# A hybrid trunk step on eight cores: key norms by head, decays taken early and kept in place, products last, the third x tile one unit later

## The chip, the cores and the metric

The kernel runs on the 8 cores of one Trainium2 chip. Each core computes one eighth of the prompt's output rows and one of the 8 samples; nothing is exchanged between cores. The time is device microseconds of the slowest core. An engine is named as the profile has it: PE (TensorE), DVE (VectorE), ACT (ScalarE), POOL (GpSimd), SP (SyncE, which issues every DMA).

## The reference, cut to what matters

One layer in float32: RMSNorm, one input projection into x, y (RG-LRU branch) and q, k, v, z (gated delta branch), an output projection, and a SwiGLU feed-forward.

```python
hn = rmsnorm(x, norm1); proj = hn @ w_in
xr, yr, qkv_raw, z, rest = split(proj)
xc, _ = causal_conv(xr, ...)                    # 4 taps
h = rglru(xc, ...)                              # gates, then a scan over time
q, k, v = split(silu(causal_conv(qkv_raw)))     # k, q divided by their norm, by head
beta, g = sigmoid(b_raw), -exp(A_log) * softplus(a_raw + dt_bias)
decay = exp(gc_i - gc_j); kkt = (k*beta) @ k.T * decay
A = I + strict_lower(kkt);  u, w = solve(A, [v*beta, k*beta*exp(gc)])
for each chunk: v_new = u - w S; o = q_dec S + (q k^T * decay) v_new; S = S*g_last + k_tail^T v_new
x = x + [gelu(y)*h, rmsnorm(o)*silu(z)] @ w_out
x = x + (silu(hf @ w_gate) * (hf @ w_up)) @ w_down;  y = rmsnorm(x, final_norm)
```

## The kernel before, in words

A core holds 1,032 tokens as columns: up to 1,024 of the prompt and 8 of its sample. The weights come in units of 1,024 x 128.

**Big tiles.** Units 0 to 11 (`BIG`) are the key, value and x tiles, over all columns. PE contracts each as 3 groups of 344 columns x 8 rows of the weight x 3 matmuls (`contract`, `mm3`, L136 to L138): the weight is split into a high part (`high_part`, a copy by ACT) and a low part (`low_part`, a subtraction by POOL in `split`, but for the first three units), and the input likewise. Six banks of PSUM hold two units in turn; banks 6 and 7 are for all the rest. After a unit, DVE scales its columns out of PSUM (`evacuate`, L1358, L1360), POOL puts in the sample's history (`history`) and keeps the last rows (`keep_state`), ACT makes the first tap (`first_tap`), DVE the other three (`convolve`, L1369), ACT the silu for keys and values. Each engine's order is written out by hand as a list of calls; semaphores make the waits.

**x tiles.** The x tiles are units 2, 5, 7 and 11. The gates of the first three are multiplied two units after the tile (`GATE_TILES`, L693), ACT makes the tanh and the decay (`gate_tanh`, `gate_decay`), DVE the recurrence in 8 steps (`recur`, three whole passes, four small ones and a scan). The last tile's gates are in the chunk loop (`GATES_IN`).

**Preparation of the keys.** For each of 9 chunks c (8 of 128 tokens, one of 8): POOL makes rows of log decays in one of two buffers (`decay_rows`, L1807), PE sums them (`decay`, L661), ACT takes the exp back into the buffer (`exp_decay`, L1062), PE turns the keys of all four heads (`turn_stat`, L671), ACT squares and sums them (`square_keys`, L1073), POOL makes the scale of the chunk (`key_scale`, L1815 to L1819), PE multiplies keys with keys (`products`, L678), DVE weighs the product with scale and decay (`weigh`, L1380) into `uu`. These steps alternate on banks 6 and 7 and are woven into PE's contractions from unit 5 on, one chunk to a group of a unit (`PREP`). `sum_decays` (L644) stands in unit 5.

**Inversion.** SP stores 32 x 32 diagonal blocks of `uu` and loads them as `acomp`. Their inverses are made in 31 steps of two operations (`eliminate`, L435 and L438): rows below `SPLIT` = 6 on DVE, the others on POOL. They are stored and loaded again as `d_all`, and DVE turns them (`turn_blocks`).

**Small tiles and the chunk loop.** Units 12 to 23 (y, q, z) are multiplied for 140 columns (`small_tile`, L736). The loop over t = 1 to 7 and its tail do, for each chunk, the rest of the inverse by blocks (`block_rows` L767, `substitute` L782, `take`, `keep_below`, `first_rows`), the key-state product (`key_state`, L794), the right side (`right_side`, L1521), the solve (`solve`, L806), the state's change and update (`state_change` L817, `update_state` L1530), and turns of keys and values (`turn`, L742). The sample's chunk, number 0, is woven into t = 4 to 7. `turn_keys(1)` waits for the evacuation of unit 10, `block_rows(1)` for that of unit 11 and for the turned blocks. Then come the output projection (L873), the feed-forward (L966) and its down projection (L983).

Of the kernel before, what the change touches and what calls it, by code (L numbers as in the profile page):

```python
# [50 lines left out]
SPLIT = 6  # L51


BIG = [("k", 0), ("k", 1), ("x", 0), ("k", 2), ("k", 3), ("x", 1), ("v", 0), ("x", 2), ("v", 1), ("v", 2),
# [11 lines left out]
BY_VECTOR = (2,)  # L66
# [28 lines left out]


def way(u):

    return 0 if u in BY_VECTOR else 1


def nth(u):

    return sum(way(v) == way(u) for v in range(2, u + 1))
# [36 lines left out]
def build(nc, i, o, scratch):  # L141
# [32 lines left out]
    xtmp_low = junk[:, :, :].rearrange("p h m -> p (h m)")  # L174
# [18 lines left out]
    eg = [A(f"eg{s}", [P, H, P]) for s in range(2)]  # L193
    acomp, xt = A("acomp", [P, BL, BL]), A("xt", [P, BL, BL])
    xtmp = A("xtmp", [P, max(SPLIT, 8) * (BL - max(SPLIT, 8))])
# [10 lines left out]
    E = Plan(nc, solve_at + 2 * 4 * H * P)  # L206
# [3 lines left out]
    for at, n in ((ring_at, 8), (ht_at, 8), (kv_at, 4), (kv_at + (4 * H * WC + 31) // 32 * 32, 4), (early_at, 4)):  # L210
# [39 lines left out]
    hi_done, lo_done = [S(f"hi_done{s}") for s in range(2)], [S(f"lo_done{s}") for s in range(2)]  # L250
# [14 lines left out]
    a_out, a_in, a8_in, sol, sol_low, sol8 = (  # L265
        S(n) for n in ("a_out", "a_in", "a8_in", "sol", "sol_low", "sol8"))
# [25 lines left out]
    PREP = 3 * 5 + 2  # L292
# [3 lines left out]
    GATES_IN = {2: ((0, 0), (0, 1), (1, 0)), 3: ((1, 1), (2, 0), (2, 1))}  # L296
# [6 lines left out]
    turned_at = {t: n for n, t in enumerate((1, 2, 3, 4, 5, 0, 6, 7, 8))}  # L303
    solved_at = {t: n for n, t in enumerate((1, 2, 3, 4, 5, 0, 6, 7, 8))}
    carried_at = {t: n for n, t in enumerate((1, 2, 3, 4, 5, 6, 7, 0, 8))}
    SOL, SOL_LOW, SOL8 = 2 + 2 * (BL - 1), 2 * (BL - 1 - SPLIT), 2 + 2 * (LS - 1)
# [41 lines left out]

    def key_cols(c):
        return slice(c * P, (c + 1) * P) if c < NC else slice(S0, S0 + LS)  # L350
# [26 lines left out]
    def weights(t):  # L377
        return eg[(NC - 1) % 2] if t else es
# [25 lines left out]
    def low_part(eng, u):  # L404

        w_raw, w_hi, w_lo = raw_part(eng, u)
        eng.wait_ge(hi_done[way(u)], nth(u))
        eng.tensor_tensor(w_lo, w_raw, f32(w_hi), ALU.subtract).then_inc(lo_done[way(u)], 1)  # L408
# [39 lines left out]
    with nc.Block() as block:  # L448
# [3 lines left out]
        def _(eng):  # L452
# [62 lines left out]
            eng.wait_ge(sol_low, SOL_LOW)  # L515
# [52 lines left out]
        def _(eng):  # L568
            def unit_ready(u):
                if u < NBIG:  # L570
                    eng.wait_ge(hi_done[way(u)], nth(u))
                    eng.wait_ge(lo_done[way(u)], nth(u))
                else:
                    eng.wait_ge(p_in[(u - NBIG) % LANES], 16 * arrivals(u))
# [63 lines left out]
            def sum_decays():  # L638

                eng.wait_ge(prefix, 2)  # L640
                n, full = NC * H, MT * H
                gp = g[:, 0:NC, :].rearrange("p c h -> p (c h)")
                for q, m in enumerate((tle, ugt, ones)):
                    eng.matmul(psum[:, 7, q * full:q * full + n], m, gp, start=True, stop=True)  # L644
                for q, m in enumerate((tle, ugt)):
                    eng.matmul(psum[0:LS, 7, q * full + n:(q + 1) * full], m[0:LS, 0:LS], g[0:LS, NC, :],
                               start=True, stop=True)
                eng.matmul(psum[:, 7, 2 * full + n:3 * full], ones[0:LS, :], g[0:LS, NC, :],
                           start=True, stop=True).then_inc(decays, 1)

            def decay(c):

                eng.wait_ge(gr_done, c + 1)
                if c == 0:
                    eng.wait_ge(graw_done, 1)
                if c == 1:
                    eng.wait_ge(dec_done, 1)
                if c >= 2:
                    eng.wait_ge(u_done, c - 1)
                if c < NC:  # L660
                    mm = eng.matmul(four(6 + c % 2), ugt, eg[c % 2][:, :, :], start=True, stop=True)  # L661
# [4 lines left out]
            def turn_stat(c):  # L666
                n = rows_of(c)
                eng.wait_ge(e_exp, c + 1)
                eng.wait_ge(silu_done, H)
                for h in range(H):  # L670
                    mm = eng.transpose(psum[0:n, 6 + c % 2, h * P:(h + 1) * P], kk[:, h, key_cols(c)], ident)  # L671
                mm.then_inc(ktr, 1)

            def products(c):
                n = rows_of(c)
                eng.wait_ge(sqk, c + 1)
                for h in range(H):
                    mm = eng.matmul(psum[0:n, 6 + c % 2, h * P:h * P + n], kk[:, h, key_cols(c)], kk[:, h, key_cols(c)],  # L678
# [17 lines left out]
            for u in range(2, NBIG):  # L696
                unit_ready(u)
                eng.wait_ge(evac_done, u - 1)
                for n in range(3):
                    at = 3 * u + n - PREP  # L700
                    for f in range(KT):
                        if (u, n, f) == (2, 1, 4):
                            turn_gates()
                        if (u, n, f) == (5, 0, 4):
                            sum_decays()
                        if (u, n, f) == (5, 1, 0):
                            decay(0)
                        if 0 <= at < MT and f == 0:
                            turn_stat(at)
                        if 0 <= at < MT and f == 4:  # L710
                            products(at)
                        if 0 <= at < MT - 1 and f == 6:
                            decay(at + 1)
# [180 lines left out]
            for t in range(1, NC):  # L894
# [7 lines left out]
                if t == 4:  # L902
                    turn_keys(0)
                if t == 5:
                    key_state(0)
                if t == 6:
                    turn_queries(0)
                if t == 7:
                    key_query(0)
# [7 lines left out]
                if t == 4:  # L917
                    turn_values(0)
                if t == 6:
# [5 lines left out]
                if t == 5:  # L925
                    solve(0)
                if t == 7:
                    inside(0)
# [5 lines left out]
            query_state(NC)  # L934
            inside(NC)
# [59 lines left out]
        def _(eng):  # L995
            def high_part(u):
                w_raw, w_hi, _ = raw_part(eng, u)
                eng.activation(w_hi, w_raw, ACT.Copy).then_inc(hi_done[way(u)], 1)  # L998
# [60 lines left out]
            def exp_decay(c):  # L1059
                eng.wait_ge(d_mm, c + 1)  # L1060
                if c < NC:
                    ins = eng.activation(eg[c % 2][:, :, :], four(6 + c % 2), ACT.Exp)  # L1062
# [4 lines left out]
            def square_keys(c):  # L1067
                n = rows_of(c)
                eng.wait_ge(ktr, c + 1)
                if c:  # L1070
                    eng.wait_ge(sqk, c)
                for h in range(H):
                    ins = eng.activation(junk[0:n, h, :], psum[0:n, 6 + c % 2, h * P:(h + 1) * P], ACT.Square,  # L1073
                                         accum_out=ssk[0:n, c, h:h + 1])
# [42 lines left out]
            def scale_of_values():  # L1117

                eng.wait_ge(ksc, MT)
# [3 lines left out]
            def exp_sums():  # L1123
# [3 lines left out]
                               psum[:, 7, 0:3 * full].rearrange("p (q n) -> p q n", n=full)[:, :, 0:n], ACT.Exp)  # L1127
                eng.activation(edec[0:LS, 0:2, NC, :],
                               psum[0:LS, 7, 0:2 * full].rearrange("p (q n) -> p q n", n=full)[:, :, n:], ACT.Exp)
                eng.activation(edec[:, 2, NC, :], psum[:, 7, 2 * full + n:3 * full], ACT.Exp).then_inc(dec_done, 1)  # L1130


            first_tap(2)
            high_part(5)
            silu(0)
            silu(1)

# [5 lines left out]
            gate_decay(0, 0, 1)  # L1143

            first_tap(4)
            exp_sums()
            high_part(7)
            exp_decay(0)
            silu(3)
            silu(4)  # L1150
            square_keys(0)
            exp_decay(1)

            square_keys(1)
            exp_decay(2)
            high_part(8)
            first_tap(5)
            square_keys(2)
            exp_decay(3)
            square_keys(3)  # L1160
            exp_decay(4)

# [883 lines left out]
```

## Time and profile before

| what | us |
|---|---|
| median of 3 runs | 464.62 (463.59 to 490.78) |
| the profiled execution's own time | 464.64 |
| its span on the slowest core (core 7) | 462.6 |
| spans of the 8 cores | 459.2 to 462.6 |
| PE busy | 425.5 (92%) |
| DVE, ACT, POOL busy | 245.2, 156.1, 146.1 |
| units 3 to 11 | about 64 to 210 |
| small tiles, then chunk loop and tail | 214 to 317 |
| output projection and feed-forward | 317 to 456 |

Busy time of an engine is the sum of its instructions; a wait is idle time ahead of an instruction, put down to what released it. The granted clock is a share of 2.4 GHz: 0.50 is 1.2 GHz.

### The profile page before, as it was taken

Reading aid. Unit: us, or ns where it says so; the run is one execution under the profiler, and the core shown is the slowest. Engines: PE = TensorE matmul, PEld = TensorE weight load, DVE = VectorE, ACT = ScalarE, POOL = GpSimd, SP = SyncE. Lnnn points to the kernel's source line nnn. Section 1 sums busy time; section 2 is a strip of 40 time slices with the busy share of each in tenths; the row PEclk is TensorE's granted clock in tenths of the full one; section 3 lists DMA queues with packets and bytes.
Section 4 is the critical chain, followed back from the end, with each engine's and each line's share of the span. In section 5 each row is a group of like instructions: output and inputs, shape, how many; then the busy total and the mean of one; then the engine's idle time right before and its main releaser. Section 6 shows DMA issues by size and latency. Waiting matters only on the chain.

```text
span 462.6 us, 7978 instructions; the slowest of 8 cores (459.2 to 462.6 us)
## 1 busy us (share of the span) xinstructions
PE 425.5 (92%) x3160; PEld 402.2 (87%) x3160; DVE 245.2 (53%) x456; ACT 156.1 (34%) x323; POOL 146.1 (32%) x241
## 2 busy tenths in 40 slices
PE   0999999999899959996998999989999999999993
PEld 0997899988787949996997898889999999999993
DVE  1891762485626879999678788965121111110002
ACT  3861552783257325231321364222310000021110
POOL 1302568234843779882224323322000000000000
PEclk9999989999999979997998999989999999999997
DMA  7852011001020312224850594069998898900001
GB/s 194 263 183 92 0 47 47 25 22 52 6 64 0 64 46 94 91 92 155 211 204 1 151 280 170 3 238 349 301 309 317 272 305 282 287 26 0 1 1 48
DMA packets 29252, 61.23 MB, mean 132 GB/s; under 512 B 12448, under 2 KB 14752, under 8 KB 29216
## 3 DMA queue, kind: packets, MB, share of 16 engines
q1 hardware_dynamic: 29216, 60.73, 41.8%
q8 instruction: 25, 0.41, 0.4%
q14 instruction: 11, 0.09, 0.1%
HBM read 58.53 MB, written 2.19 MB: 131 GB/s over the span
## 4 chain that ended last, share of the span: by engine, by line
PE 66%; DVE 15%; issue 6%; ACT 5%; POOL 5%; DMA 2%; POOLq 0%; DVEq 0%; SPq 0%; ACTq 0%
PE psum L966 18%; PE psum L983 9%; PE psum L736 5%; PE psum L136 5%; PE psum L137 5%; PE psum L138 5%; DVE xt L438 3%; PE psum L873 3%; DVE xtmp L435 2%; PE psum L693 2%; PE psum L782 2%; PE psum L742 2%; PE psum L794 2%; PE psum L767 2%; DMA xs<-in_x_t 2%
## 5 line engine op out<-in xcount | busy, mean ns | idle before, releaser
L136 PE MATMUL psum<-ht,w_hi 128*128 128x344 f32 x288 | 102.9, 357 | 11.8 <-DVE w_lo L1324 11.8
L137 PE MATMUL psum<-ht,w_hi 128*128 128x344 f32 x288 | 94.1, 327 | 0.0
L138 PE MATMUL psum<-ht,w_lo 128*128 128x344 f32 x288 | 93.8, 326 | 0.0
L966 PE MATMUL psum<-hfs,plain 128*128 128x136 f32 x704 | 81.9, 279 | 0.0
L966 PEld LDWEIGHTS psum<-hfs,plain 128*128 128x128 f32 x704 | 81.7, 190 | 0.0
L136 PEld LDWEIGHTS psum<-ht,w_hi 128*128 128x128 f32 x288 | 56.0, 194 | 15.2 <-issue 13.9
L137 PEld LDWEIGHTS psum<-ht,w_hi 128*128 128x128 f32 x288 | 56.0, 195 | 3.3 <-issue 2.2
L138 PEld LDWEIGHTS psum<-ht,w_lo 128*128 128x128 f32 x288 | 55.9, 194 | 0.0
L1701 DVE TENSOR_TENSOR gu<-psum,rs_own 128x272 f32<-128x272 f32 x22 | 9.7, 442 | 63.4 <-PE psum L966 63.4
L983 PE MATMUL psum<-hh,plain 128*128 128x136 f32 x352 | 42.1, 279 | 0.0
L983 PEld LDWEIGHTS psum<-hh,plain 128*128 128x128 f32 x352 | 41.4, 190 | 0.0
L408 POOL TENSOR_TENSOR w_lo<-w_raw,w_hi 128x1024 fp32r<-128x1024 f32 x9 | 23.8, 2649 | 23.8 <-ACT w_hi L998 23.8
L1301 ACT ACTIVATE sg<-gu 128x136 f32<-128x136 f32 x22 | 7.0, 317 | 71.8 <-DVE gu L1701 71.8
L1677 DVE TENSOR_TENSOR xo<-xo,psum 128x136 f32<-128x136 f32 x16 | 4.7, 295 | 47.1 <-PE psum L983 39.2
L736 PE MATMUL psum<-xq,plain 128*128 128x140 f32 x192 | 26.3, 297 | 0.0
L445 POOL TENSOR_TENSOR uu<-cst,d_all 128x512 f32<-128x512 f32 x8 | 10.4, 1294 | 48.4 <-PE psum L767 48.4
L736 PEld LDWEIGHTS psum<-xq,plain 128*128 128x128 f32 x192 | 25.4, 204 | 0.0
L1358 DVE TENSOR_TENSOR raw<-psum,rs_b 128x344 f32<-128x344 f32 (+1 forms) x36 | 16.6, 502 | 14.8 <-PE psum L138 11.2
L693 PE MATMUL psum<-rb_xc,rg_w 128*128 128x346 f32 (+1 forms) x48 | 18.8, 497 | 5.1 <-DVE rb_xc L1369 5.1
L1369 DVE SCALAR_TENSOR_TENSOR rb_xc<-raw,conv_w,rb_xc 128x1035 f32<-128x1035 f32 x12 | 20.3, 1695 | 3.9 <-ACT rb_xc L1050 3.7
L1369 DVE SCALAR_TENSOR_TENSOR kk<-raw,conv_w,kk 128x1035 f32<-128x1035 f32 x12 | 16.8, 1402 | 10.3 <-ACT kk L1053 10.0
L1380 DVE SCALAR_TENSOR_TENSOR uu<-psum,kscale,eg 128x128 f32<-128x128 f32 x32 | 9.0, 344 | 21.8 <-POOL kscale L1819 12.7
(247 smaller groups left out, 721.3 us busy)
## 6 DMA issues: line engine op xcount, KB each, us to landing
plain<-in_w SPq DMA_DIRECT2D x86, 512.0 KB, 6.5
w_raw<-in_w SPq DMA_DIRECT2D x10, 512.0 KB, 4.0
xs<-in_x_t SPq DMA_DIRECT2D x8, 516.0 KB, 7.6
w_raw<-in_w SPq DMA_DIRECT2D x2, 384.0 KB, 9.1
xo<-in_x_t SPq DMA_DIRECT2D x1, 544.0 KB, 10.4
out_y<-hf SPq DMA_DIRECT2D x2, 272.0 KB, 2.7
rg_w<-in_rg_w SPq DMA_DIRECT2D x1, 512.0 KB, 5.4
scratch_a<-uu SPq DMA_DIRECT2D x32, 16.0 KB
```

Source lines behind the costliest of these rows:

```text
L136: pe.matmul(out, w_hi, x_hi, start=start, stop=False)
L137: pe.matmul(out, w_hi, x_lo, start=False, stop=False)
L138: return pe.matmul(out, w_lo, x_hi, start=False, stop=stop)
L408: eng.tensor_tensor(w_lo, w_raw, f32(w_hi), ALU.subtract).then_inc(lo_done[way(u)], 1)
L438: eng.tensor_tensor(x[:, r0:r1, j + 1:], x[:, r0:r1, j + 1:], part, ALU.subtract).then_inc(sem, 1)
L693: eng.matmul(psum[:, gate_bank(j, n, q), 0:m], rg_w[:, j, q, :], rb_xc[:, a:a + m], start=True, stop=True).then_inc(gate_mm, 1)
L736: mm = eng.matmul(small_bank(u), plain[home(u)][:, f, :], xq[:, f, :], start=f == 0, stop=f == KT - 1)
L873: mm = eng.matmul(bank(b, P, NO), plain[home(u)][:, f, :], mixs[f], start=f == 0, stop=f == KT - 1)
L966: mm = eng.matmul(bank(2 * (f % 2) + q, P, NO), plain[home(u)][:, d, :], hfs[:, d, :], start=d == 0, stop=d == KT - 1)
L983: mm = eng.matmul(bank(4 + d % 2, P, NO), plain[home(u)][:, n % KT, :], hh[:, f, :], start=f == 0, stop=f == FT - 1)
L1358: eng.tensor_tensor(row[:, HIST + a:HIST + e], big_bank(u, n)[:, 0:e - a], rs_b[:, a:e], ALU.mult)
L1369: eng.scalar_tensor_tensor(out=dst, in0=raw[u % 2][:, q:q + WC], scalar=taps(u, q), in1=dst, op0=ALU.mult, op1=ALU.add).then_inc(conv, 1)
```

## The change

- `BIG`: x tile 2 becomes unit 8 instead of 7, value head 1 unit 7. `GATES_IN` moves the last x tile's gates from t = 2, 3 to t = 3, 4; the sample's chunk is woven in one step later, its `key_query` and `inside` after the loop's last substitution and after `query_state(8)`.
- The norms are taken by head: 12 turns (`turn_stat(k)`: head k // 3, chunks of part k % 3), the first six in unit 3, each followed by `square_keys(k)`. The scales of all chunks are made at once by DVE (`key_scales`), with a reciprocal.
- The decays of chunk c are written by POOL into `uu[:, c]`, all nine in a row, summed by PE in units 3 and 4, and their exp stays in `uu`; one buffer `eg` is left for the last chunk.
- The products stand in units 6 and 7, four rows of three matmuls apart. `sum_decays` stands in unit 7, in bank 6.
- Low parts from unit 3 on are made by DVE. `evacuate` takes the first two groups in one instruction. The inversion is DVE's alone, 31 steps on all rows. The recurrence of x tile 2 goes from the inversion's place to the head of the chunk loop.

```diff
-SPLIT = 6
+BIG = [..., ("v", 0), ("v", 1), ("x", 2), ("v", 2),
...
+    TURNS = 3 * H
+    FIRST_TURNS = 6
+    TURN_AT = {24 * 3 + 2 * k: k for k in range(6)} | {124: 6, 127: 7, 130: 8, 142: 9, 144: 10, 146: 11}
+    DECAY_AT = {88: 0, 90: 1, 92: 2, 93: 3, 95: 4, 112: 5, 114: 6, 116: 7, 118: 8}
+    GRAM_AT = {152 + 4 * c: c for c in range(MT)}
+    SUMS_AT = 188
-    GATES_IN = {2: ((0, 0), (0, 1), (1, 0)), 3: ((1, 1), (2, 0), (2, 1))}
+    GATES_IN = {3: ((0, 0), (0, 1), (1, 0)), 4: ((1, 1), (2, 0), (2, 1))}
...
+            def turn_stat(k):
+                h = k // 3
+                eng.wait_ge(silu_done, h + 1)
+                if k == 0:
+                    eng.wait_ge(graw_done, 1)
+                elif k in (FIRST_TURNS, FIRST_TURNS + 1):
+                    eng.wait_ge(e_exp, NC + k - FIRST_TURNS)
+                elif k > 1:
+                    eng.wait_ge(sqk, k - 1)
+                for c in chunks_of(k):
+                    at = c % 4 * P
+                    mm = eng.transpose(psum[0:rows_of(c), turn_bank(k), at:at + P], kk[:, h, key_cols(c)], ident)
+                mm.then_inc(ktr, 1)
...
             def products(c):
-                eng.wait_ge(sqk, c + 1)
+                if c < 2:
+                    eng.wait_ge(sqk, TURNS - 1 + c)
+                else:
+                    eng.wait_ge(u_done, c - 1)
...
+                        at = 3 * KT * u + KT * n + f
+                        if at in TURN_AT:
+                            turn_stat(TURN_AT[at])
+                        if at in DECAY_AT:
+                            decay(DECAY_AT[at])
+                        if at in GRAM_AT:
+                            products(GRAM_AT[at])
+                        if at == SUMS_AT:
                             sum_decays()
```

The new order on ACT from the fifth high part on:

```python
silu(0); silu(1); high_part(5); first_tap(2)
for k in range(FIRST_TURNS): square_keys(k)
for c in range(5): exp_decay(c)
gate_tanh(0, 0); first_tap(3); gate_tanh(0, 1); gate_tanh(0, 2); high_part(6)
gate_decay(0, 0); exp_decay(5); exp_decay(6); first_tap(4); exp_decay(7); exp_decay(8)
gate_decay(0, 1); high_part(7); silu(3)
for k in range(6, 9): square_keys(k)
silu(4)
for k in range(9, TURNS): square_keys(k)
first_tap(5); high_part(8); first_tap(6); gate_tanh(1, 0); gate_tanh(1, 1); high_part(9)
gate_tanh(1, 2); gate_decay(1, 0); exp_sums(); gate_decay(1, 1); scale_of_values()
high_part(10); silu(6); first_tap(7); high_part(11); first_tap(8); silu(7)
```

and on DVE:

```python
convolve(1); low_part(3); reciprocal; low_part(4); evacuate(2); convolve(2); low_part(5)
evacuate(3); convolve(3); low_part(6); evacuate(4); convolve(4); low_part(7); recur(0, all)
evacuate(5); convolve(5, 1); key_scales(); weigh(0); convolve(5, 2); weigh(1); convolve(5, 3)
weigh(2); low_part(8); weigh(3); evacuate(6); weigh(4); convolve(6, 1); weigh(5)
convolve(6, 2); weigh(6); convolve(6, 3); weigh(7); low_part(9); weigh(8); evacuate(7)
recur(1, 0, 1, 2); low_part(10); recur(1, 3 to 7); convolve(7); evacuate(8); convolve(8); low_part(11)
eliminations(0, 8); evacuate(9); eliminations(8, 24); evacuate(10); eliminations(24, 31)
convolve(9); evacuate(11); convolve(10)
# head of the loop: recur(2, 0, 1, 2) before turn_blocks(1) and right_side(1)
# t = 1: recur(2, 3 to 7) before update_state(1); t = 2: convolve(11, 1, 2) before, (11, 3) after update_state(2)
# t = 5: recur(3, 0); t = 6: recur(3, 1); t = 7: recur(3, 2 to 7) before first_rows(8), old_part(0) after the update
```

## Rows read from the trace of the kernel before

**Rows 1.** Stretches of core 7: length; busy us (instructions) by engine; clock; DMA
```profile
58.50:211.00 152.50, 142.24 (x850) 130.74 (x848) 103.54 (x171) 71.79 (x149) 95.66 (x164) 0.97 0.16 49
...
240.00:318.00 78.00, 73.41 (x631) 66.12 (x631) 61.82 (x137) 25.01 (x67) 24.51 (x40) 0.96 0.46 151
```

**Rows 2.** Waits of PE: engine, line, releaser: us in total, times, longest
```profile
PE psum L693 <- DVE rb_xc L1369: 5.1, 1, 5.1
PE psum L742 <- DVE raw L1360: 4.3, 1, 4.3
...
PE psum L794 <- DVE st L1530: 1.6, 1, 1.6
PE psum L661 <- POOL eg L1807: 1.5, 2, 0.8
PE psum L678 <- ACT junk L1073: 1.4, 2, 0.9
...
PE psum L671 <- ACT eg L1062: 0.6, 1, 0.6
```

**Rows 3.** Short stretches after PE's waits; the clock is third from the right
```profile
172.00:174.00 2.00, 2.00 (x6) 1.52 (x6) 0.77 (x3) 1.69 (x2) 1.42 (x6) 0.50 0.17 27
...
218.00:220.00 2.00, 2.00 (x15) 2.00 (x15) 1.97 (x2) 0.90 (x1) 1.05 (x1) 0.80 0.39 63
...
246.00:248.00 2.00, 2.00 (x12) 2.00 (x11) 1.99 (x6) 0.27 (x1) 0.00 (x0) 0.53 0.00 0
```

**Rows 4.** Timeline of PE in unit 5: start us, us, engine, line, operation
```profile
99.71 0.32 PE L137 MATMUL psum<-ht,w_hi 128*128 128x344 f32 x1
99.86 0.32 PE L138 MATMUL psum<-ht,w_lo 128*128 128x344 f32 x1
```

**Rows 5.** Timelines of ACT (90 to 99 us) and of DVE's evacuation 4
```profile
90.53 0.51 DVE L1358 TENSOR_TENSOR raw<-psum,rs_b 128x336 f32<-128x336 f32 x1 [3.27 <-PE psum L138]
90.95 0.16 DVE L1360 TENSOR_TENSOR raw<-psum,rs_b 128x8 f32<-128x8 f32 x1
...
90.54 1.28 ACT L1100 ACT_TABLE_LOAD   x1
91.84 1.07 ACT L1100 ACTIVATE rb_t<-rb_t 128x1035 f32<-128x1035 f32 x1
92.81 1.15 ACT L1053 ACTIVATE kk<-raw,conv_w 128x1035 f32<-128x1035 f32 x1
...
95.53 1.04 ACT L998 ACTIVATE w_hi<-w_raw 128x1024 fp32r<-128x1024 f32 x1
96.47 0.57 ACT L1062 ACTIVATE eg<-psum 128x512 f32<-128x512 f32 x1
...
98.36 1.07 ACT L1057 ACTIVATE kk<-kk 128x1035 f32<-128x1035 f32 x1
```

**Rows 6.** Low parts by engine: duration ns min/median/max, first and last start
```profile
L408 POOL TENSOR_TENSOR w_lo<-w_raw,w_hi x9: 2370/2406/3502, 50.8 to 177.6; 128x1024 fp32r<-128x1024 f32 x9
...
L408 DVE TENSOR_TENSOR w_lo<-w_raw,w_hi x1: 1219/1219/1219, 32.7 to 32.7; 128x1024 fp32r<-128x1024 f32 x1
```

**Rows 7.** Timeline of DVE, operations of the inversion; POOL's own ended at 207.4
```profile
183.84 0.51 DVE L435 TENSOR_TENSOR xtmp<-xt,acomp 128x156 f32<-128x156 f32 x1
...
207.52 0.23 DVE L435 TENSOR_TENSOR xtmp<-xt,acomp 128x66 f32<-128x66 f32 x1
...
212.20 0.17 DVE L435 TENSOR_TENSOR xtmp<-xt,acomp 128x6 f32<-128x6 f32 x1
```

**Rows 8.** Timeline of DVE: two recurrence steps, the copy for solve 1, a tap
```profile
102.61 1.24 DVE L1403 TENSOR_TENSOR rb_xc<-rb_i,rb_t 128x1035 f32<-128x1035 f32 x1
...
104.61 2.31 DVE L1413 TENSOR_TENSOR_SCAN rb_i<-rb_r,rb_xc 128x1035 f32<-128x1035 f32 x1
...
235.55 0.40 DVE L1515 COPY rhs<-vp 128x512 f32<-128x512 f32 x1
...
242.82 1.30 DVE L1369 SCALAR_TENSOR_TENSOR rb_xc<-raw,conv_w,rb_xc 128x1035 f32<-128x1035 f32 x1
```

**Rows 9.** Timeline of PE: solve 1 and the sample's inside product
```profile
236.79 1.08 PE L806 MATMUL psum<-rhs,uu 128*128 128x128 f32 x8
...
302.46 1.04 PE L852 MATMUL psum<-z_new_s,es 8*8 8x128 f32 x8
```

More of the change, by code:

```diff
@@ L94, in arrivals @@
     return (u - NBIG) // LANES + 1
[L97 to L104, printed above, removed]
 class Plan:
@@ L192, in build @@
     solve_at = A.at
-    eg = [A(f"eg{s}", [P, H, P]) for s in range(2)]
+    eg = A("eg", [P, H, P])
     acomp, xt = A("acomp", [P, BL, BL]), A("xt", [P, BL, BL])
-    xtmp = A("xtmp", [P, max(SPLIT, 8) * (BL - max(SPLIT, 8))])
     ht_at = A.at
@@ L249, in build @@
     w_in, p_in = [S(f"w_in{s}") for s in range(NA)], [S(f"p_in{s}") for s in range(LANES)]
-    hi_done, lo_done = [S(f"hi_done{s}") for s in range(2)], [S(f"lo_done{s}") for s in range(2)]
+    hi_done, lo_done = S("hi_done"), S("lo_done")
     first_hi, first_lo = [S(f"first_hi{s}") for s in range(2)], [S(f"first_lo{s}") for s in range(2)]
@@ L347, in toks, with chunks_of, turn_bank @@
         return slice(m * P, m * P + rows_of(m))
+    def chunks_of(k):
+        part = k % 3
+        return range(4 * part, min(4 * part + 4, MT))
+    def turn_bank(k):
+        return 6 + k % 2 if k < FIRST_TURNS else 7 - k % 2
     def key_cols(c):
@@ L377, in weights @@
     def weights(t):
-        return eg[(NC - 1) % 2] if t else es
+        return eg if t else es
     def state(t):
@@ L664, in decay @@
                 mm.then_inc(d_mm, 1)
[L666 to L672, printed above, removed]
             def products(c):
                 n = rows_of(c)
-                eng.wait_ge(sqk, c + 1)
+                if c < 2:
+                    eng.wait_ge(sqk, TURNS - 1 + c)
+                else:
+                    eng.wait_ge(u_done, c - 1)
                 for h in range(H):
-                    mm = eng.matmul(psum[0:n, 6 + c % 2, h * P:h * P + n], kk[:, h, key_cols(c)], kk[:, h, key_cols(c)],
+                    mm = eng.matmul(psum[0:n, 7 - c % 2, h * P:h * P + n], kk[:, h, key_cols(c)], kk[:, h, key_cols(c)],
                                     start=True, stop=True)
@@ L934, in _ @@
             query_state(NC)
+            inside(0)
             inside(NC)
@@ L1065, in exp_decay, with square_keys @@
                 ins.then_inc(e_exp, 1)
[L1067 to L1074, printed above, removed]
+            def square_keys(k):
+                eng.wait_ge(ktr, k + 1)
+                if k:
+                    eng.wait_ge(sqk, k)
+                for c in chunks_of(k):
+                    n, h = rows_of(c), k // 3
+                    ins = eng.activation(junk[0:n, c % 4, :], psum[0:n, turn_bank(k), c % 4 * P:c % 4 * P + P],
+                                         ACT.Square, accum_out=ssk[0:n, c, h:h + 1])
                 ins.then_inc(sqk, 1)
@@ L1370, in convolve, with key_scales @@
                                              op0=ALU.mult, op1=ALU.add).then_inc(conv, 1)
+            def key_scales():
+                eng.wait_ge(sqk, TURNS)
+                eng.wait_ge(beta_done, 1)
+                full, last = (slice(0, P), slice(0, NC)), (slice(0, LS), slice(NC, MT))
+                for q, c in (full, last):
+                    ins = eng.tensor_scalar(kvar[q, c, :], ssk[q, c, :], EPS, None, ALU.add)
+                ins.then_inc(small, 1)
+                eng.wait_ge(small, 1)
+                for q, c in (full, last):
+                    ins = eng.reciprocal(kscale[q, c, :], kvar[q, c, :])
+                ins.then_inc(small, 1)
+                eng.wait_ge(small, 2)
+                for q, c in (full, last):
+                    ins = eng.tensor_tensor(kscale[q, c, :], kscale[q, c, :], beta[q, c, :], ALU.mult)
+                ins.then_inc(ksc, 1)
+                eng.wait_ge(ksc, 1)
             def weigh(c):
@@ L1877, in _ @@
             ins.then_inc(tables, 1)
[L1879 to L1898 removed]
+            eng.wait_ge(u_done, MT)
+            eng.tensor_tensor(es[:, :, :], es[:, :, :], over(tle[0:LS, 0:LS], LS), ALU.mult).then_inc(masked[0], 1)
+            finish_rg(1)
+            rows_beside(9)
+            rows_beside(10)
+            rows_beside(11)
             def turned_blocks(t):
```

315 lines of the change are left out of this document (135 added, 180 removed).

## The prediction, made before the changed kernel was run

> **What bounds the kernel now.** I read the totals by stretch first, then the waits of TensorE, then its clock, and last the order of time on each engine. TensorE is busy in 142 of the 152 us of the big tiles and in 73 of the 78 us of the chunk loop [rows 1]. It is the bound nearly everywhere, and a change that leaves its arithmetic alone can win only its idle time and the time at the lower clock.
>
> The waits [rows 2] say where that idle time lies. While the keys are prepared (units 5 to 8) there are three kinds of small waits, 1.5 + 1.4 + 0.6 = 3.5 us. The gates of the third x tile wait 5.1 us for its convolution (L693). The first turn of the keys in the chunk loop waits 4.3 us (L742) for the evacuation of unit 10, which stands behind the inversion in VectorE's order. In the loop, L794 waits 1.6 us for VectorE's state update.
>
> The granted clock [rows 3] adds to this. After the 5.1 us stand TensorE runs at 0.50, that is 1.2 GHz, from 170.4 to a little after 174; after the 4.3 us stand at 0.50 from 214 until inside the row 218:220 (0.80). Half of each stretch is lost, about 1.9 and 2.2 us. The 1.6 us wait before L794 is also followed by a row at 0.53. The waits under 0.9 us were followed by none.
>
> **What goes.** The third x tile becomes unit 8 and its gates unit 10. Its convolution then ends, in my walk through VectorE's order, near 177.5, and the gates ask for it near 181.3: 5.1 + 1.9 go. Evacuation 10 now stands ahead of the last seven inversion steps and ends some 6 us before the keys' turn asks for it: 4.3 + 2.2 go. Products come late, four apart, with two banks, and in the walk each finds its bank weighed already: 3.5 go. The sum is 17.0 us.
>
> **What comes in the big tiles.** TensorE's pace is 0.157 us a matmul, so 0.48 us for a row of three [rows 4].
> - *Unit 3.* Two turns of head 0 pass; the third needs the squares of the first, which ScalarE makes after the first tap of unit 2. That costs about 0.9 us by the walk; bounds are 0 (the squares come sooner) and 1.5 (each further turn also waits a little). I take 0.9. The moved decays need the rows made by GpSimd, which now makes nine in a row right after the prefix; the fifth is ready some 3 us before use. Three more and shorter groups of turns cost about 0.4.
> - *Unit 5.* Here the change puts a long wait. Turn 6 stands at row 4 of unit 5, so TensorE asks for it 4 x 0.48 = 1.9 us after unit 4 ends, and it needs the silu of key head 2. ScalarE's order before that silu is: first tap of unit 4, two exps, square root, high part of 7, silu. The tap needs the evacuation of unit 4, whose last part (0.51 + 0.15 us) can only follow the end of unit 4. From [rows 5], the evacuation's parts among them: tap 1.15 + exps 0.57 and about 0.2 + table load 1.28 + root 1.07 + high part 1.04 + table load 1.28 + silu 1.07 = 7.7, less about 0.4 where neighbours overlap by 0.1 each: 7.3. With the evacuation that is 8.0 after the end of unit 4; less 1.9: TensorE stands 6.1 us. Behind it on its queue are the rest of unit 5 and everything else, so nothing hides it. The stand is longer than the 5.1 us one, so it is followed by the low clock: 1.9 more. Bounds: 5.0 us (overlaps larger) and 8.5 with the clock's 2.2.
> The two table loads decide a third of this term; the rows have each at 1.28 us.
> The Trainium skill (ScalarE: Activation LUTs, Table sets: the hidden batching unit) prices a change of table set at about 2.7 us, so by it the stand would be 6.1 + 2 x 1.4 = 8.9 us; the trace disagrees, and its 1.28 decides.
> - *Low parts.* On VectorE one of 1,024 columns takes 1.22 us (the nine on GpSimd take 2.4 or more) [rows 6]. In the new order each is made a unit or more before TensorE asks. The contractions hide them; if that cover went, each would cost up to 1.2.
> The sum is 0.9 + 0.4 + 8.0 = 9.3, so the chunk loop would begin 17.0 - 9.3 = 7.7 us earlier.
>
> **The inversion** leaves GpSimd. VectorE now does 31 steps of two operations over (j+1)(31-j) columns, 5,456 columns in all. With GpSimd still, 66 columns took 0.23 and 6 took 0.17 [rows 7]: 0.165 us + 1.04 ns a column. So 62 x (0.165 + 0.035 gap) + 2 x 5,456 x 1.04 ns = 23.7 us. Beside GpSimd's own steps 156 columns took 0.51 instead of 0.33. The dear end is the 26.3 us that VectorE's share takes now, plus 2 x 2,925 added columns x 1.04 ns = 32.4 us. I take 23.7, because GpSimd has only copies left then. At that price the block turn is done 0.6 us before TensorE asks for the first block rows; there is no slack for more.
> The Trainium skill (SBUF — State Buffer, Who interferes with whom) says that a VectorE instruction with two SBUF inputs shuts out, or is shut out by, a GpSimd instruction that reads SBUF. By that rule the sum is 23.7; the rows at 66 and 156 columns agree.
>
> **What comes in the chunk loop.** The recurrence of the third x tile (7 us) is moved out of the big tiles, where VectorE hid it, into the loop's head. Its parts are in [rows 8]: three passes at 1.24 (3.8 with gaps) and the small steps with the scan 2.31 (3.1).
> - The three passes stand right before the copy that solve 1 waits for. The copy now ends at 235.95 and the solve starts at 236.79 [rows 8, 9], 0.8 slack: TensorE stands 3 us. The scan replaces two taps (2 x 1.30) ahead of state update 1: 0.5. At the second key-state product 3.8 + 0.5 = 4.3 are lost; the low clock in between is covered by the same wait.
> - At t = 2 the three taps of the last x tile stand around update 2. TensorE saves the gates that moved away, and VectorE, the bound there, loses 0.2. TensorE stands 2.2 us, so the low clock comes: 1.6, and 0.3 from the third tap.
> - t = 4 to 6: three gates come to t = 4 (1.7), the sample group moves by one step; what one step gains the next loses: 0.
> - t = 7: one more pass of the last recurrence (1.3) goes before the first rows of chunk 8, and the sample's key-query product, now ahead of the last substitution, waits for the old part behind update 7: 1.8 in all.
> - The sample's inside product (1.04, [rows 9]) leaves a wait and enters the full tail: 1.0.
> The sum is 4.3 + 0.2 + 1.9 + 0 + 1.8 + 1.0 = 9.2. Bounds: 3.5 (only what the first two passes and the inside product must cost) and 13.
>
> The later work (output projection, feed-forward) is untouched and TensorE-bound. The weights' loads shift with the buffers.
>
> **Sum.** The profiled run took 464.64 us for a span of 462.6; the median shown is 464.62, the same. 464.6 - 7.7 + 9.2 = 466.1, so **466**.
>
> **Rivals.**
> - *A, the loop hides the recurrence.* VectorE is idle for 16 of the loop's 78 us [rows 1], which speaks for it; that TensorE needs VectorE's copy at once after the three passes speaks against. If only 1.5 of the 9.2 is lost: 466.1 - 7.7 = 458. Chance 0.18.
> - *B, slower: the inversion sets the loop's start.* Place: VectorE's steps from unit 9 to unit 11. Price: 32.4 - 23.7 = 8.7, of which 0.6 is slack. It decides once the inversion takes over 24.3 us. 466 + 8 = 474. Against it: GpSimd is idle there. Chance 0.15. Together with a dearer loop it reaches 478.
> - *C, the stand in unit 5 does not come*, because evacuation or silu are released otherwise than I read: 466 - 8.0 = 458. The order on ScalarE speaks against. Chance 0.08.
> The forecast's own case, new waits as large as the old ones but elsewhere, has 0.55, with its own range 462 to 470. The last 0.04 are mishaps that I don't see.
>
> **Numbers.** The forecast is 466 and the range 457 to 473: down to A and C, up to B's edge. What a measurement of this kernel can tell from no change is about 2%, 9.3 us: faster means below 455.3 and needs A and C together or all prices at their kind ends, 0.07. Slower means above 473.9, half of B and the dear ends, 0.13. Within: 0.80.
>
> **What would show it.** Right: TensorE's longest wait after the start is at the turns of the keys (L671's successor) for a silu, about 6 us near 103 to 109, with a row at 0.50 behind it. No wait at the gates of the third x tile nor at the loop's first turn of keys. Unit 11 ends some 1 to 3 us before 209.6. A wait of about 3 us at the first solve, and 1 to 3 us at the second and third key-state products. Inversion operations of 256 columns at 0.43, not 0.6. Wrong: the silu is there in time, the solve isn't held, or the block turn comes after the five small tiles.

## The result: slower by 1.5%

The changed kernel took **471.44 us** (median, 469.01 to 471.97), the kernel before 464.30 beside it (463.59 to 464.62, and one execution of 490.78): a ratio of **1.0149**, 95% interval 1.0101 to 1.0196. Executions like that one, in which the cores of a die show a lower granted clock and take longer, are left out of the ratio and of every variant's time below, and since on the chips of the later experiments all executions of the kernel before were of this kind (medians 481.8 to 482.7), each variant there is compared with the changed kernel on the same chip and not with the kernel before. Forecast were 466, that is 1.5 us more than before, with a range of 457 to 473 and "within 2%". The time lies in the range, 5.4 us above the forecast, and the sign is clear: slower, but by less than 2%. The profiled execution took 470.99 us, its slowest core (core 4) a span of 469.1, 6.5 more than the 462.6 of before.

The page of the changed kernel, core 4:

```profile
PE 428.0 (91%) x3160; PEld 406.1 (87%) x3160; DVE 238.9 (51%) x459; ACT 156.1 (33%) x323; POOL 83.8 (18%) x155
```

TensorE's busy time rose from 425.5 to 428.0 with the same work, because more of it ran at 1.2 GHz. GpSimd's fell from 146.1 to 83.8; VectorE took the inversion and the low parts over and is still busy for less time than before (245.2): its taps of the x tiles take 1.29 us on average where they took 1.70. That GpSimd's quiet is the reason fits this, but no run tests it alone. Neither total says where the time went. The waits of TensorE do (engine, line, releaser: us in total, times, longest):

```profile
PE psum L663 <- ACT kk L1062: 7.2, 2, 6.7
PE psum L812 <- DVE rhs L1557: 3.9, 1, 3.9
PE psum L773 <- DVE d L446: 3.7, 1, 3.7
PE psum L674 <- POOL uu L1842: 2.2, 1, 2.2
PE psum L788 <- DVE uu L1549: 2.1, 1, 2.1
PE psum L800 <- DVE st L1572: 1.6, 1, 1.6
PE psum L663 <- ACT junk L1081: 1.2, 1, 1.2
```

Set beside [rows 2], the waits for the gates (now L701), for the products (L686) and at the loop's first turn of keys (L748) are gone. Those for the decays and for the turns left units 5 to 8, but new ones stand at the same operations earlier on (L674 and L663). New too are the silu (L663), the first block rows (L773) and the first solve (L812).

**The stand in unit 5.** Timelines of TensorE and ScalarE:

```profile
109.95 1.11 PE L663 MATMUL psum<-cst,kk 128*128 128x128 f32 x4 [6.71 <-ACT kk L1062]
...
102.00 1.16 ACT L1058 ACTIVATE kk<-raw,conv_w 128x1035 f32<-128x1035 f32 x1 [3.82 <-DVE raw L1365]
103.07 0.58 ACT L1067 ACTIVATE eg<-psum 128x512 f32<-128x512 f32 x1
...
104.21 1.28 ACT L1108 ACT_TABLE_LOAD   x1
105.50 1.07 ACT L1108 ACTIVATE rb_t<-rb_t 128x1035 f32<-128x1035 f32 x1
106.48 1.04 ACT L1003 ACTIVATE w_hi<-w_raw 128x1024 fp32r<-128x1024 f32 x1
107.53 1.28 ACT L1062 ACT_TABLE_LOAD   x1
108.83 1.07 ACT L1062 ACTIVATE kk<-kk 128x1035 f32<-128x1035 f32 x1
```

From the start of the tap (102.00) to the end of the silu (109.90) are 7.90 us, where 7.3 were forecast. The 0.6 more is the copy of the last chunk's exp into `eg` (L1067, 0.58), a whole extra instruction in front of the one that stays in `uu`; the forecast's two exps were one of 512 columns and one of about 0.2.

**The first block rows and the first solve.** The columns of the stretches are: start and end; length; busy us (instructions) of PE, PEld, DVE, ACT, POOL; clock; DMA share; GB/s.

```profile
110.00:112.00 2.00, 2.00 (x8) 2.00 (x9) 1.94 (x2) 0.90 (x7) 0.00 (x0) 0.50 0.00 0
112.00:114.00 2.00, 2.00 (x9) 1.94 (x9) 1.79 (x6) 0.24 (x2) 0.00 (x0) 0.50 0.00 0
114.00:116.00 2.00, 2.00 (x11) 2.00 (x10) 1.61 (x1) 1.15 (x8) 0.33 (x3) 0.68 0.00 0
...
222.00:224.00 2.00, 2.00 (x11) 2.00 (x11) 0.41 (x1) 0.29 (x1) 0.36 (x1) 0.50 0.58 92
224.00:226.00 2.00, 2.00 (x11) 2.00 (x10) 0.15 (x1) 0.00 (x0) 2.00 (x2) 0.50 1.09 199
226.00:228.00 2.00, 2.00 (x12) 2.00 (x12) 0.51 (x2) 0.00 (x0) 0.41 (x3) 0.52 0.93 234
...
240.00:242.00 2.00, 2.00 (x11) 2.00 (x11) 1.39 (x5) 0.72 (x3) 0.00 (x0) 0.50 0.03 8
242.00:244.00 2.00, 2.00 (x13) 2.00 (x12) 1.30 (x3) 1.54 (x2) 0.00 (x0) 0.50 0.00 0
244.00:246.00 2.00, 2.00 (x15) 2.00 (x15) 1.83 (x5) 0.00 (x0) 0.00 (x0) 0.75 0.00 0
```

Each of the three longest stands, 6.7, 3.7 and 3.9 us, is followed by some 5 to 6.5 us at 0.50, that is 1.2 GHz: 2.6, 3.2 and 2.9 us lost (a busy row of 2 us at 0.50 loses 1.0). Whoever adds only the waits, 14.3 us, misses 8.7.

Why the block turn is late is seen on SP and VectorE:

```profile
196.55 12.14 SPq L464 DMA_DIRECT2D plain<-in_w  x4
208.74 0.42 SPq L516 DMA_DIRECT2D scratch_d<-xt  x1
217.36 1.01 SPq L519 DMA_DIRECT2D d_all<-scratch_d  x2
...
193.64 0.42 DVE L439 TENSOR_TENSOR xt<-xt,junk 128x252 f32<-128x252 f32 x1
...
204.41 0.21 DVE L439 TENSOR_TENSOR xt<-xt,junk 128x31 f32<-128x31 f32 x1
...
220.31 0.45 DVE L1651 STREAM_TRANSPOSE d_turned<-d_all 128x256 f32<-128x256 f32 x1 [6.20 <-DMA d_all<-scratch_d]
```

The inversion has ended by 204.6, before unit 11 ends at 207.7. But the store of the inverses (L516) is issued only at 208.74. It stands in SP's order behind the loads of units 18 and 19, and these wait for unit 11 to free their space. Once issued it takes until 217.36, with those two loads put on the queue just ahead of it. In the kernel before, the same store stood behind the same loads, but there the inversion ended at 212.6, and the loads had a head start of 2.1 us. SP's wait for the store's landing, in the kernel before and in the changed one:

```profile
SPq L519 <- DMA scratch_d<-xt: 3.1, 1, 3.1
```
```profile
SPq L519 <- DMA scratch_d<-xt: 8.2, 1, 8.2
```

### The profile page after: what moved, and what is told of

The parts are those of the page before. It is cut to its first block, busy times and chain, and to the rows that moved or that the text cites. A ratio compares the mean times of both kernels' runs of the same rounds, so it can differ in the third digit from the quotient of the medians.

```text
span 469.1 us, 7882 instructions; the slowest of 8 cores (461.9 to 469.1 us)
## 1 busy us (share of the span) xinstructions
PE 428.0 (91%) x3160; PEld 406.1 (87%) x3160; DVE 238.9 (51%) x459; ACT 156.1 (33%) x323; POOL 83.8 (18%) x155
## 4 chain that ended last, share of the span: by engine, by line
PE 81%; DVE 6%; DMA 4%; POOL 3%; issue 2%; ACT 2%; POOLq 0%; SPq 0%; DVEq 0%; ACTq 0%
PE psum L971 17%; PE psum L124 9%; PE psum L126 9%; PE psum L125 9%; PE psum L988 9%; PE psum L701 3%; PE psum L742 3%; PE psum L879 3%; PE psum L788 2%; PE psum L800 2%; PE psum L748 2%; DMA scratch_d<-xt 2%; PE psum L773 2%; PE psum L812 2%; PE psum L686 2%
## 5 line engine op out<-in xcount | busy, mean ns | idle before, releaser
L124 PE MATMUL psum<-ht,w_hi 128*128 128x344 f32 x288 | 102.7, 357 | 10.2 <-DVE w_lo L1326 10.2
L124 PEld LDWEIGHTS psum<-ht,w_hi 128*128 128x128 f32 x288 | 56.0, 194 | 13.7 <-issue 12.1
L1796 POOL COPY states<-raw 128x3 f32<-128x3 f32 x12 | 3.3, 276 | 93.4 <-DVE raw L1365 93.4
L788 PE MATMUL psum<-uu,mp 128*96 128x96 f32 (+2 forms) x192 | 17.3, 238 | 2.3 <-DVE uu L1549 2.1
L788 PEld LDWEIGHTS psum<-uu,mp 128*96 128x96 f32 (+2 forms) x192 | 14.8, 150 | 5.2 <-DVE uu L1549 2.3
L1374 DVE SCALAR_TENSOR_TENSOR kk<-raw,conv_w,kk 128x1035 f32<-128x1035 f32 x12 | 15.5, 1296 | 6.7 <-ACT kk L1058 6.5
L1374 DVE SCALAR_TENSOR_TENSOR rb_xc<-raw,conv_w,rb_xc 128x1035 f32<-128x1035 f32 x12 | 15.5, 1294 | 5.4 <-ACT rb_xc L1055 5.3
L701 PE MATMUL psum<-rb_xc,rg_w 128*128 128x346 f32 (+1 forms) x48 | 16.9, 454 | 0.0
```

What stands on the lines that cost most here:

```text
L124: pe.matmul(out, w_hi, x_hi, start=start, stop=False)
L701: eng.matmul(psum[:, gate_bank(j, n, q), 0:m], rg_w[:, j, q, :], rb_xc[:, a:a + m], start=True, stop=True).then_inc(gate_mm, 1)
L788: mm = eng.matmul(psum[0:n, 3, h * P + first:(h + 1) * P], mp[:, h, 0:n], inverse(t)[:, h, first:], start=True, stop=True)
L1374: eng.scalar_tensor_tensor(out=dst, in0=raw[u % 2][:, q:q + WC], scalar=taps(u, q), in1=dst, op0=ALU.mult, op1=ALU.add).then_inc(conv, 1)
```

## The experiments

The variants are compared with the changed kernel run again, `a0_changed_again`, on the same chip.

> The changed kernel without any edit, beside the ones below. Both theories: 469 to 472, with the same three waits of TensorE as in its first trace (6.7 at the silu, 3.7 at the block rows, 3.9 at the solve).

Measured: 470.47 us (468.80 to 472.93), the 471.44 of the first comparison within 1 us.

### Each of the three waits by itself

**Silu early** (`e1_silu_early`): on ScalarE the silu of key head 2 goes ahead of the first tap of unit 4, the root and a high part.

```diff
-first_tap(4); exp_decay(7); exp_decay(8); gate_decay(0, 1); high_part(7); silu(3)
+exp_decay(7); exp_decay(8); silu(3); first_tap(4); high_part(7); gate_decay(0, 1)
```

> The changed kernel, with the silu of key head 2 and the two last exps moved ahead of the first tap of unit 4 on ScalarE (and the square root behind the high part of 7). Theory 1 (the silu's place on ScalarE is the price, and nothing else stands behind it): the 6.7 us wait at the seventh turn falls under 1.5 us, its 2 us of low clock go too, and the time falls from 471.4 to about 463. Rival (VectorE, which then has under 10 us of idle time left between 103 and 160, becomes the bound): the wait falls the same way but comes back before the chunk loop, and the time is 467 to 469. Rival 2 (the wait is covered later anyway): 471.

Measured: 461.73 us (460.86 to 463.18), 8.7 below the changed kernel and 1.3 below the first theory's 463. TensorE's remaining wait in unit 5 is 1.4 us for squares, and the clock stays at full speed where it was at 0.50 (stretch of core 4):

```profile
110.00:112.00 2.00, 2.00 (x15) 2.00 (x14) 1.97 (x2) 1.62 (x2) 0.00 (x0) 1.00 0.03 8
```

So one order of six calls was worth 6.7 of wait and about 2.6 of clock, less the 1.4 that comes. That is 7.9 of the 8.7 gained, so little behind the wait gave it back: the block rows waited 4.2 us instead of 3.7.

**Store first** (`e2_store_first`): the loads of units 18 and 19 are issued behind the store and its reload.

```diff
-for u in range(NBIG, NBIG + 8): load_w(u)        # ahead of the store
+for u in range(NBIG, NBIG + 6): load_w(u)
...
-for u in range(NBIG + 8, NBIG + 16): load_w(u)   # behind the reload
+for u in range(NBIG + 6, NBIG + 16): load_w(u)
```

> The changed kernel, with SyncE's loads of units 18 and 19 moved from ahead of the store of the inverses to behind its reload. Theory 1 (the store stands behind weight loads in SyncE's order and in the DMA queues): the store is issued within 0.3 us of the last inversion step instead of 4.2 us after it, lands in about 3.5 us instead of 8.6, the 3.7 us wait at the first block rows falls under 1 us, the low clock behind it goes, and the time falls from 471.4 to 466 to 467. Rival (TensorE then only waits at the first solve instead, for VectorE's three recurrence passes): the block rows come 3.7 us sooner but the solve's wait grows by as much, and the time stays at 470 to 471.

Measured: 466.50 us (466.42 to 466.64), 4.0 below the changed kernel, as the first theory had it. SP's timeline:

```profile
206.32 0.33 SPq L516 DMA_DIRECT2D scratch_d<-xt  x1
209.22 1.01 SPq L519 DMA_DIRECT2D d_all<-scratch_d  x2
```

SP's wait for the store's landing, and the first block rows, which start without a wait; the one at the solve stays at 3.9:

```profile
SPq L519 <- DMA scratch_d<-xt: 2.5, 1, 2.5
```
```profile
219.30 1.03 PE L773 MATMUL psum<-d,uu 128*128 128x96 f32 x8
```

The store lands in 2.9 us instead of 8.6. Only two lines of SP's order were touched, so the wait at the block rows was SP's order, not VectorE's inversion and not the price of its operations. The Trainium skill (DMA: Bandwidth & Descriptors, Queues, rings and completion order) says that the write which counts a DMA's semaphore up "lands only after every earlier write from that SDMA engine". That agrees: 8.6 us behind two loads of 512 KB just issued, 2.9 without them. Whether the store's data or only the sign of its landing came late, no row tells.

**Recurrence in the gap** (`e3_recur_in_gap`): the three whole passes of the third x tile's recurrence go from behind the first state's clearing to ahead of the block turn, where VectorE was idle for 6.2 us.

```diff
 scale_rows(0)
+recur(2, 0, 1, 2)
 turn_blocks(0)
...
 memset(st)
-recur(2, 0, 1, 2)
```

> The changed kernel, with the first three passes of the third x tile's recurrence moved from behind the zeroing of the state into the 6.2 us in which VectorE waits for the reloaded blocks. Theory 1 (the passes cost TensorE what the forecast put them at, 3 us at the solve and 3.8 by the second key-state product, with the low clock behind): the 3.9 us wait at the first solve falls under 1 us and the time falls from 471.4 to 466 to 467.5. Rival (the loop hides them, only the late blocks cost): the time stays at 470.5 to 471.5.

Measured: 467.64 us (465.88 to 468.00), 2.8 below the changed kernel and a little above the first theory's 466 to 467.5. The wait at the solve is gone, and its copy takes 0.40 us again where it took 1.44. The block rows' wait is 2.0 on the slowest core of this run, and the key-state product of chunk 2 now waits 2.0 for VectorE's state update where it had no wait: part of the gain is given back. VectorE's copy and GpSimd's neighbour in the changed kernel, and the copy in this one:

```profile
237.59 1.44 DVE L1557 COPY rhs<-vp 128x512 f32<-128x512 f32 x1
...
237.47 1.28 POOL L446 TENSOR_TENSOR d<-cst,d_turned 128x512 f32<-128x512 f32 x1
```
```profile
231.60 0.40 DVE L1557 COPY rhs<-vp 128x512 f32<-128x512 f32 x1
```

GpSimd's instruction begins 0.12 us ahead of the copy; the copy ends 0.28 after it. That is 1.04 us more on the path to the solve, about as much as the solve's wait (3.9) exceeds the forecast (3). The Trainium skill (SBUF — State Buffer, SBUF: two separate sides) calls the port pair that the two engines share an "exclusive lock": of a GpSimd instruction and a VectorE one that needs the pair, whichever starts first has it for its whole length. The two rows agree.

### The three together

`e4_all_three` takes the silu and the store as above; the recurrence's passes stand behind the first block diagonal and the second taking:

```diff
 block_diagonal(d0)
+recur(2, 0, 1)
 scale_rows(1); keep_below(1)
+recur(2, 2)
...
-recur(2, 0, 1, 2)          # behind the clearing of the state
```

> All three edits at once: the silu ahead, the store ahead of the loads, and the three recurrence passes spread over VectorE's waits behind the first block turn (two behind it, one behind the first mask). Theory 1 (three waits, each on the path, that add up): the time falls by 8 + 4.5 + 4.5 to about 454 to 456, which is 2% below the kernel before. Rival (VectorE is the bound once the waits are gone): 459 to 463, with TensorE's waits in the first two steps of the chunk loop.

Measured: 455.21 us (454.32 to 456.44), 15.3 below the changed kernel. The single gains add to 8.7 + 4.0 + 2.8 = 15.5. The three causes are separate, and each is real. What is left in TensorE's waits:

```profile
PE psum L800 <- DVE st L1571: 3.7, 2, 2.0
PE psum L674 <- POOL uu L1842: 2.2, 1, 2.2
PE psum L788 <- DVE uu L1548: 2.1, 1, 2.1
```

### The decays

> The three edits together, and on VectorE the reciprocal of the decay's argument ahead of the low part of unit 3. Theory 1 (the first summed decay waits 2.2 us because GpSimd's chain of small operations stood 1.4 us behind that low part): the wait at L674 falls from 2.2 to about 0.8 and the time from 455.2 to 454. Rival (the chain is held by VectorE's taps, whose two-input operations slow it from 0.27 to 1.2 us each, and an earlier start only moves which ones are slowed): the wait stays at 1.5 to 2.2 and the time at 455.

`e5_reciprocal_first` is the kernel above with VectorE's reciprocal for the prefix ahead of `low_part(3)`. Measured: 454.99 us (454.66 to 455.23), where it was 455.21; the decays' wait went from 2.2 to 1.9. The theory of the late start failed and the rival came. GpSimd waits only 0.59 us for the reciprocal, 1.43 before the edit, but from the operation ahead of it (L1818) to the end of its chain it is 14.5 us in both kernels: what was won was lost again on the way. Its timeline in this kernel:

```profile
59.29 1.05 POOL L1821 TENSOR_TENSOR sp<-sp 128x40 f32<-128x40 f32 x1 [0.59 <-DVE sp L1460]
60.42 1.11 POOL L1822 TENSOR_TENSOR sp<-sp 128x40 f32<-128x40 f32 x1
...
63.79 0.31 POOL L1826 TENSOR_SCALAR sp<-sp 128x40 f32<-128x40 f32 x1
64.18 1.27 POOL L1825 TENSOR_TENSOR sp<-sp 128x40 f32<-128x40 f32 x1
65.53 1.28 POOL L1826 TENSOR_SCALAR sp<-sp 128x40 f32<-128x40 f32 x1
```

The same operations of 40 columns take 0.25 to 0.31 us alone and 1.05 to 1.28 beside VectorE's operations of 1,035 columns. Six are caught so here, five in the changed kernel, three in the kernel before. No run removed the decays' wait; the chain on another engine wasn't tried.

### The recurrence spread over the loop

`e6_spread_steps` adds to this: the small steps and the scan of tile 2 go behind `key_tail(1)` instead of ahead of state update 1; at t = 7 one pass of the last recurrence stays ahead of the first rows, its small steps and scan go behind the old part of the sample's chunk.

```diff
 key_tail(1)
+recur(2, 3 to 7)
 scale_values(1)
...
-if t == 1: recur(2, 3 to 7)      # ahead of the update
-if t == 7: recur(3, 2 to 7)      # ahead of first_rows(8)
+if t == 7: recur(3, 2)
...
 if t == 7: old_part(0)
+if t == 7: recur(3, 3 to 7)
```

> The one above, with the scan of the third x tile before the first scaled values instead of before state update 1, and the small steps and scan of the last x tile behind update 7 and the sample's old part instead of before the first rows of chunk 8. Theory 1 (in the loop each recurrence step costs what it delays): the waits of 2.0 (state product 2) and 2.1 (last substitution) fall under 0.7 each, with less low clock, and the time falls by 3 to 6 us to 449 to 451. Rival (VectorE is full there, the waits move to the right sides behind them): 453 to 454.

Measured: **448.82 us** (447.84 to 450.32), 6.2 below the kernel without these two edits. The waits at the key-state product of chunk 2 (2.0) and at the last substitution (2.1) are gone. The page's busy times, and the first of TensorE's waits behind the start:

```profile
PE 417.7 (94%) x3160; PEld 395.2 (89%) x3160; DVE 239.1 (54%) x459; ACT 157.8 (35%) x324; POOL 85.6 (19%) x155
```
```profile
PE psum L663 <- ACT junk L1081: 3.0, 2, 1.6
PE psum L674 <- POOL uu L1842: 1.9, 1, 1.9
PE psum L800 <- DVE st L1571: 1.6, 1, 1.6
```

TensorE's busy time is 10.3 us less than in the changed kernel for the same 3,160 matmuls. That goes with the granted clock, 0.989 on average over this core where it was 0.965: fewer stands, so less work at 1.2 GHz.

> The kernel of the spread steps once more, beside runs of the kernel before that may be undisturbed this time. My theory: its 448.8 us hold again, within 1.5 us, so the ratio to the kernel before is 448.8 / 464.3 = 0.967, with an interval that leaves out 0.98. Rival: the 448.8 belonged to that chip (there the changed kernel took 470.5, where it took 471.4 at first), and here it is 451 to 455, a ratio of 0.97 to 0.98.

On another chip it took 449.8 and 451.4 us: the first is what the theory expected, the second falls in the rival's 451 to 455. The changed kernel beside it:

> The changed kernel without an edit, beside the same runs of the kernel before. My theory: 470 to 472 us and a ratio to the kernel before of 1.013 to 1.017, as in the first comparison. Rival: the first comparison was of one chip, and here the two kernels are within 1.005 of each other.

It took 469.1 to 471.4 us. So the difference of some 20 us between the two holds on both chips. Against the first comparison's 464.30 the spread version is 448.8 / 464.3 = 0.967, but the two were not measured side by side. The ratios to the kernel before that both expectations name stay open.

### One part of the change alone, in the kernel before

`b1_evac_alone` gives the kernel before only the earlier evacuation of unit 10, behind step 13 of the inversion:

```diff
-eliminations(10, 31); evacuate(10)
+eliminations(10, 14); evacuate(10); eliminations(14, 31)
```

> The kernel before with one edit: the evacuation of unit 10 moved ahead of most of the inversion (after step 13 instead of after step 30) on VectorE. Theory 1 (the 4.3 us wait at the loop's first turn of keys only hides a second one: the block turn stands behind the same VectorE work either way): the wait at the turn goes, a wait of 4 to 5 us appears at the first block rows with the low clock behind it, and the time stays within 1.5 us of 464.3. Rival (the sum of the prediction, 4.3 + 2.2 by this part alone): 458.

On cores 0 to 5 of its profiled execution, where the granted clock was 0.973 to 0.977, the stretch from the end of unit 2 to the end of the kernel took 397.9 to 400.0 us; in the kernel before it took 397.6 to 400.0 on the eight cores. No gain. The 4.3 us wait at the turn of the keys is gone, and another stands in its place at a small tile (L736). On cores 1 and 4 the releaser is a load of weights, on cores 0, 2, 3 and 5 VectorE's scaling of an earlier small tile, which stands in its order behind six taps and the evacuation of unit 11. Core 1's wait, and core 3's row:

```profile
PE psum L736 <- DMA plain<-in_w: 5.0, 1, 5.0
```
```profile
219.42 4.07 PE L736 MATMUL psum<-xq,plain 128*128 128x140 f32 x16 [5.36 <-DVE y_own L1547]
```

So the wait that the change took away had, in the kernel before, the next one right behind it. The theory was right in time and size and wrong in place: it expected the wait at the first block rows. This rests on one profiled execution of each kernel.

## Why the prediction came out as it did

**The stretches.** The forecast's 17.0 us of removed time holds 2.2 us of low clock *behind* the loop's first turn of keys, so by stretches it belongs to the loop's head. Drawn that way, in us against the kernel before:

| stretch | forecast | slowest core of each | mean of eight cores |
|---|---|---|---|
| start to the end of unit 2 | 0 | -2.9 | -0.2 |
| unit 3 to the loop's first turn of keys | -5.5 | -3.4 | -4.1 |
| head of the loop, to the key-state product of chunk 2 | +2.1 | +9.5 | +6.4 |
| rest of the loop and its tail | +4.9 | +3.1 | +2.8 |
| output projection and feed-forward | 0 | +0.2 | +0.3 |
| sum | +1.5 | +6.5 | +5.2 |

**Units 3 to 11: forecast -5.5, measured -3.4 on the slowest cores.**
- *Start:* unit 2 ends at 61.3 instead of 64.2 on the two cores that are compared. The wait for the first weights was 10.2 and 11.8 us there. It differs as much between cores of one run (9.1 to 11.6 us in the changed kernel), so this is not the change's, and over eight cores it cancels.
- *Removed, 14.8 of the 17.0:* the waits went, as the rows show.
- *Turns in unit 3, forecast 0.9 + 0.4:* two waits, 0.5 for the silu and 1.2 for squares, 1.7.
- *Decays, forecast 0, measured 2.2:* a missed step. The prediction looked at the fifth row of GpSimd, but the first one decides: it waits for the prefix chain, which ended at 73.8, and takes 1.0 us, while TensorE asked at 73.2.
- *Unit 5, forecast 6.1 + 1.9, measured 6.7 + 2.6:* mechanism, place and releaser as forecast; the exp of the last chunk of 128 tokens is two instructions, and the low clock lasts until inside the row 114:116, longer than behind the 5.1 us stand of [rows 3]. The two table loads took 1.28 us each again. By the 2.7 of the Trainium skill (ScalarE: Activation LUTs, Table sets: the hidden batching unit) the stand would have been 8.9; it was 6.7.
- *Low parts, forecast 0:* no wait for one behind the first.
- The sum is -14.8 + 1.7 + 2.2 + 9.3 = -1.6. The stretch shows -3.4; where the other 1.8 us come from was not traced.

**Inversion: price right, consequence wrong.** An operation of 252 columns took 0.42 us, one of 31 took 0.21; the forecast's line (0.165 us + 1.04 ns a column) gives 0.43 and 0.20. It ended 3 us before unit 11 did. The prediction then said that the block turn is done 0.6 us before TensorE asks. *This is the step that failed*: the way of the inverses through SP's queue was put at no new cost. The store waited 4.1 us for a place in SP's order, on every core, and took 8.6 us instead of 3.4 (6.0 to 8.6 over the eight cores, 2.6 to 4.3 in the kernel before). The prediction named "the block turn comes after the five small tiles" as what would prove it wrong, and that came, by 3.7 us on the slowest core. Rival B had the right place, the late block turn, and a wrong cause.

How long this wait is differs by core, and it picks the slowest one. One profiled execution of the changed kernel, every core:

| core | 0 | 1 | 2 | 3 | 4 | 5 | 6 | 7 |
|---|---|---|---|---|---|---|---|---|
| wait at the block rows (L773), us | 3.1 | 2.0 | 2.8 | 1.6 | 3.7 | 1.2 | 3.3 | 1.3 |
| span, us | 467.7 | 465.1 | 464.2 | 465.4 | 469.1 | 461.9 | 467.3 | 465.3 |

The three longest waits are the three longest spans. The silu wait (6.7), the solve (3.9) and the decays (2.2) are the same on all eight.

**Chunk loop.** The stretches of the slowest cores, from one key-state product to the next:

| stretch | forecast | measured |
|---|---|---|
| first turn of keys to the product of chunk 2 | 2.1 | 9.5 |
| t = 2 | 0.2 | -1.4 |
| t = 3 | 1.9 | 1.5 |
| t = 4 to 6 | 0 | -0.3 |
| t = 7 | 1.8 | 1.6 |
| tail | 1.0 | 1.6 |

The head holds the error. Its new waits and their low clock are 3.7 + 3.2 + 3.9 + 2.9 = 13.7 us, where the kernel before lost 1.6 in a wait and 2.4 behind the 4.3 us stand: 9.7 more, of the 9.5 measured. With the store first (`e2`) the head is 2.6 us longer than before on the mean of eight cores, where 2.1 were forecast. So the store's delay is most of the error, and the 1.04 us by which GpSimd delayed the copy are of the size of the rest. The solve's wait came as forecast (3, measured 3.9) and for the reason given: `e3` moved the passes and it went. From t = 2 on the forecast sums to 4.9 and the trace to 3.0; this miss hid a part of the others.

**Rivals.** A (the loop hides the recurrence) was wrong by the order that was written; in `e6`, by another order, the waits it caused are gone. C (no stand in unit 5) fell with the 6.7 us. The range held the time; the forecast was low mainly by one queue and one chain. And the largest new loss, the 9.3 us of unit 5, had been forecast, at 8.0: without its wait (`e1`) the time is 461.7, no longer above the 464.3 of before, while without the store's delay (`e2`) it is 466.5, still above.

## What to carry to other kernels

When work moves ahead of a transfer, walk the issuing queue too: what stands ahead of the store in its order, what that waits for, and how many bytes it puts on the queue just before. When TensorE stands for long, price the slow clock behind the stand with it: here it made 6.7 into 9.3. And a change may lose by its order alone: the same work in another order on three engines went from 470.5 to 448.8 us.

## What the runs showed of the hardware that was not expected

- A store of 512 KB landed in 6.0 to 8.6 us right behind two loads of 512 KB (eight cores of the changed kernel), in 2.6 to 4.3 where these were issued 1.2 to 2.7 us ahead of it (the kernel before), and in 2.6 to 2.9 with no load in the 7 us ahead (`e2_store_first`).
- The wait of 2.2 us at the decays is the same on all eight cores of the changed kernel, but a low clock follows it only on cores 0, 3, 5 and 7. Here core 4 and core 0 behind it:

```profile
76.00:78.00 2.00, 2.00 (x11) 1.39 (x9) 0.00 (x0) 0.60 (x1) 2.00 (x3) 1.00 0.00 0
```
```profile
76.00:78.00 2.00, 2.00 (x8) 2.00 (x7) 0.00 (x0) 0.60 (x1) 2.00 (x3) 0.50 0.00 0
```

  The 1.6 us wait at L800 of core 4 is followed by one, as in the kernel before:

```profile
260.00:262.00 2.00, 2.00 (x16) 1.88 (x15) 1.86 (x7) 0.59 (x2) 1.14 (x6) 0.50 0.04 8
```

  So the length of a wait alone doesn't tell whether the clock falls; of the stands of 3.7 us and more all were followed by it.
- Small GpSimd operations (40 columns) went from 0.25 to 0.31 up to 1.05 to 1.3 us beside VectorE's long ones, and a VectorE copy of 512 columns from 0.40 to 1.44 beside one of GpSimd.
